# Hybrid decoder step with expert retrieval: gate-table zeros moved to earlier stages, V-row gathers interleaved with activation gathers, first block's coefficients in a buffer of their own

### What is the reference?

```python
def block(xb):                       # peer(h, w_q, sub_keys, u_tab, v_tab)
    q = (xb @ w_q).reshape(PEER_BLOCK, PEER_HEADS, 2, D_KEY // 2)
    s = jnp.einsum('thpc,pnc->thpn', q, sub_keys).astype(jnp.float32)
    sv, si = lax.top_k(s, PEER_TOPK)
    cand = (sv[:, :, 0, :, None] + sv[:, :, 1, None, :]).reshape(...)
    best, flat = lax.top_k(cand, PEER_TOPK)
    ...
    idx = i1 * N_KEYS + i2
    gate = jax.nn.softmax(best, axis=-1)
    act = jax.nn.gelu(jnp.einsum('thkd,td->thk', u_tab[idx], xb), approximate=False)
    return jnp.einsum('thk,thkd->td', gate * act, v_tab[idx])
```

### What was edited?

The four transfers that write zeros to the gate table are issued two in the HGRN stage and two in the RWKV preparation, instead of four in the solve. POOL gathers V's rows 0 and 1 before it waits for the activations, then 16 columns of activations, then, after the second block sum, each further row behind at most two columns (`acts_for`); VectorE adds the rows at steps 10 + 12j/7. Block 0's coefficients get a buffer of their own, `coef_0`, made of the first half of the first product with the gates, which VectorE now computes before the low halves of V blocks 0 and 1; ScalarE writes their high half before the last two GELUs. `sq14` moves into a used-up part of `hid`.

```diff
 HGRN stage, block.sync
                 sp.dma_start(sth[:], inp["state_h"]).then_inc(states_in, 16)
+                sp.wait_ge(g_clear, 1)
+                for n in range(0, 2):
+                    sp.dma_start(g_dram[32 * n:32 * n + 32].rearrange("b p t -> p b t"),
+                                 zero_g[:].unsqueeze(1).to_broadcast([P, 32, SEQ])).then_inc(g_zeroed, 16)
                 sp.wait_ge(st_ready, NCH)
 RWKV preparation, block.sync
                 sp.dma_start(lora[:], inp["lora"].rearrange("p (a f) -> p a f", a=2)).then_inc(lora_in, 16)
+                for n in range(2, 4):
+                    sp.dma_start(g_dram[32 * n:32 * n + 32].rearrange("b p t -> p b t"),
+                                 zero_g[:].unsqueeze(1).to_broadcast([P, 32, SEQ])).then_inc(g_zeroed, 16)
                 sp.wait_ge(sh_done, 2)
 solve, block.sync
-                sp.wait_ge(g_clear, 1)
-                for n in range(4):
-                    sp.dma_start(g_dram[32 * n:32 * n + 32].rearrange("b p t -> p b t"),
-                                 zero_g[:].unsqueeze(1).to_broadcast([P, 32, SEQ])).then_inc(g_zeroed, 16)
 retrieval
-        row_step = lambda j: 8 + 2 * j if j < 20 else 46 + 5 * (j - 19) // 3
+        row_step = lambda j: 10 + 12 * j // 7
+        acts_for = lambda r: min(64, 16 + min(2 * (r - 2), r + 5))
-        sq14 = big_mem.sb("sq14", [P, 16])
+        coef_0 = big_mem.sb("coef_0", [P, 2, TP], F32R)
 block.gpsimd
-                pool.wait_ge(idx_moved, 48)
-                for half in range(2):
-                    pool.wait_ge(hs_out[half], 16 * (NBLK // 16))
...
+                pool.wait_ge(idx_moved, 48)
+                for j in range(2):
+                    gather_v(j)
+                for half in range(2):
+                    pool.wait_ge(hs_out[half], 16 * (NBLK // 16))
                 for j in range(16):
                     gather_act(j)
-                for j in range(4):
-                    gather_v(j)
-                for j in range(16, 64):
-                    gather_act(j)
-                    if j >= 28 and j % 3 == 0:
-                        gather_v(4 + (j - 30) // 3)
-                for j in range(4 + (63 - 30) // 3 + 1, 64):
-                    gather_v(j)
+                pool.wait_ge(t_mm, V0 + 2)
+                for r in range(2, 64):
+                    for j in range(acts_for(r - 1) if r > 2 else 16, acts_for(r)):
+                        gather_act(j)
+                    gather_v(r)
 block.scalar
                 for n in range(V0 + 2):
-                    high(n)
+                    if n != V0:
+                        high(n)
...
+                    if n == V0 - 1:
+                        high(V0)
+                        act.wait_ge(g_used, 1)
+                        act.activation(coef_0[:, 0], hid[:, 0], ACT.Copy).then_inc(c0_hi, 1)
 block.tensor, block_sum(v)
-                    a_hi, a_lo = (t[k % 2][:, TP * (v % 2):TP * (v % 2) + TP] for t in (ch, cl))
+                    a_hi, a_lo = (coef_0[:, 0], coef_0[:, 1]) if v == 0 else (t[k % 2][:, TP * (v % 2):TP * (v % 2) + TP] for t in (ch, cl))
-                    pe.wait_ge(c_hi, k + 1)
+                    pe.wait_ge(c0_hi if v == 0 else c_hi, k + 1)
-                    pe.wait_ge(c_lo, k + 1)
+                    pe.wait_ge(c0_lo if v == 0 else c_lo, k + 1)
 block.vector
                 for n in range(lows[0], V0 + 2):
                     low(n)
-                gated(0)
+                    if n == V0 - 1:
+                        gated(0)
+                    if n == V0:
+                        dve.wait_ge(c0_hi, 1)
+                        dve.tensor_tensor(coef_0[:, 1], hid[:, 0], coef_0[:, 0], ALU.subtract).then_inc(c0_lo, 1)
```

More of the change, by code:

```diff
@@ L1603, in build_program @@
         acc_s = used_up(D)
-        both = used_up(TP)[:, 0:64]
+        both_and_rest = used_up(TP)
+        both, sq14 = both_and_rest[:, 0:64], both_and_rest[:, 64:80]
         x2 = used_up(3 * D).rearrange("p (i d) -> p i d", i=3)
@@ L1673, in build_program @@
         g_added, g_listed = ([sem(f"{n}{i}") for i in range(2)] for n in ("g_added", "g_listed"))
-        (raw_out, keys_in, t_hi, t_lo, t_mm, q_ready, s_full, s_ready, e_in, e_out, hs_done, low_dead, h_done,
+        (c0_hi, c0_lo, raw_out, keys_in, t_hi, t_lo, t_mm, q_ready, s_full, s_ready, e_in, e_out, hs_done, low_dead, h_done,
          idx_ready, idx_moved, gate_ready, tok_ready, coef_ready, s_added, both_ready, g_used, c_hi, c_lo,
          y_full14, y_sum, sq14d, rt14, rc14, y_done) = (sem(n) for n in (
-             "raw_out", "keys_in", "t_hi", "t_lo", "t_mm", "q_ready", "s_full", "s_ready", "e_in", "e_out", "hs_done",
+             "c0_hi", "c0_lo", "raw_out", "keys_in", "t_hi", "t_lo", "t_mm", "q_ready", "s_full", "s_ready", "e_in", "e_out", "hs_done",
              "low_dead", "h_done", "idx_ready", "idx_moved", "gate_ready", "tok_ready", "coef_ready", "s_added",
```

### What does the profiler show before the change?

How to read it: one execution, slowest core, us unless ns; L and a number is a source line. 1 busy time by engine, 2 the same in 40 slices (tenths; PEclk the granted TensorE clock), 3 DMA queues, 4 the chain that set the end, 5 groups by cost and what they waited for, 6 DMA issues and landing times.

```text
span 1374.8 us, 23966 instructions
## 1 busy us (share of the span) xinstructions
PE 1258.9 (92%) x9388; PEld 1101.2 (80%) x9388; DVE 957.9 (70%) x2085; ACT 629.1 (46%) x986; POOL 465.9 (34%) x434
## 2 busy tenths in 40 slices
PE   6999886657988799999999999999888989999997
PEld 5988753557843799999999999999876768888885
DVE  4466696721242366898899988986466779999996
ACT  4433215111111344676666766677533434444444
POOL 1030111001000000006777677776178853334320
PEclk9999767787579799999999999999999999999999
DMA  6432110493021433445555555545577899999993
GB/s 225 138 123 77 62 71 17 174 366 109 2 96 39 157 123 108 161 164 161 155 160 159 158 161 162 154 154 171 180 254 236 303 357 365 353 347 359 352 324 127
DMA packets 104575, 253.11 MB, mean 184 GB/s; under 512 B 18768, under 2 KB 51920, under 8 KB 103440
## 3 DMA queue, kind: packets, MB, share of 16 engines
q1 hardware_dynamic: 82704, 213.66, 45.9%
q0 software_dynamic: 19456, 33.74, 7.6%
q10 hardware_dynamic: 2304, 4.20, 0.8%
HBM read 224.16 MB, written 27.33 MB: 183 GB/s over the span
## 4 chain that ended last, share of the span: by engine, by line
PE 53%; POOL 7%; DVE 2%; issue 2%; ACT 1%; DMA 1%; ACTq 0%; DVEq 0%; POOLq 0%
PE ps L1893 18%; PE ps L1863 12%; PE ps L1867 12%; PE ps L1864 11%; POOL act_s L1752 6%; POOL rows_v L1758 1%; PE ps L1877 1%; DVE lo L1940 1%; DMA rows_v<-in_v,idx_v 1%; ACT hi L1778 0%; DVE hid L2041 0%; DMA hs_scratch<-rows_v 0%; DMA raw<-in_w_q 0%; ACT ps L1824 0%; ACT L1805 0%
## 5 line engine op out<-in xcount | busy, mean ns | idle before, releaser
L1778 ACT ACTIVATE hi<-raw 128x1024 fp32r<-128x1024 f32 x272 | 288.6, 1061 | 395.2 <-PE ps L1893 196.8
L1863 PE MATMUL ps<-xh,hi 128*128 128x320 f32 x1152 | 343.4, 312 | 6.5 <-ACT hi L1778 6.5
L1864 PE MATMUL ps<-xl,hi 128*128 128x320 f32 x1152 | 341.5, 310 | 0.0
L1744 POOL DMA_INDIRECT gate_scratch<-gring x256 | 249.2, 974 | 259.6 <-DVE rows_v L2054 175.2
L1940 DVE TENSOR_TENSOR lo<-raw,hi 128x1024 fp32r<-128x1024 f32 x152 | 185.7, 1222 | 88.2 <-ACT hi L1778 87.9
L1863 PEld LDWEIGHTS ps<-xh,hi 128*128 128x128 f32 x1152 | 217.3, 189 | 9.5 <-ACT hi L1778 6.8
L1864 PEld LDWEIGHTS ps<-xl,hi 128*128 128x128 f32 x1152 | 217.4, 189 | 0.0
L1867 PE MATMUL ps<-xh,lo 128*128 128x320 f32 x1152 | 193.4, 310 | 0.5 <-DVE lo L1940 0.4
L1940 DVE TENSOR_TENSOR lo<-ps,hi 128x1024 fp32r<-128x1024 f32 x120 | 146.9, 1224 | 59.9 <-ACT ps L1824 58.6
L1867 PEld LDWEIGHTS ps<-xh,lo 128*128 128x128 f32 x1152 | 175.6, 189 | 1.4 <-DVE lo L1940 1.3
L1893 PE MATMUL ps<-lo,xh 128*128 128x512 f32 x512 | 142.8, 401 | 15.5 <-DVE lo L1940 15.5
(11 more groups left out here) (370 smaller groups left out, 1617.6 us busy)
## 6 DMA issues: line engine op xcount, KB each, us to landing
raw<-in_uT SPq DMA_DIRECT2D x128, 512.0 KB, 3.4
raw<-in_v SPq DMA_DIRECT2D x128, 512.0 KB, 5.1
gate_scratch<-zero_g SPq DMA_DIRECT2D x4, 4096.0 KB, 29.5
gring<-gate_scratch SPq DMA_DIRECT2D x64, 256.0 KB, 5.6
wraw<-in_w_in SPq DMA_DIRECT2D x30, 512.0 KB, 3.3
raw<-in_w_q SPq DMA_DIRECT2D x16, 512.0 KB, 3.3
wo<-in_w_out SPq DMA_DIRECT2D x4, 1024.0 KB, 11.4
hs_scratch<-rows_v ACTq DMA_DIRECT2D x16, 256.0 KB
```

Source lines behind the costliest of these rows:

```text
L1744: pool.indirect_dma_start(g_rows, bass.IndirectOffsetOnAxis(ap=idx_g[:, i, j:j + 1], axis=0), gates[:, i, j:j + 1], None).then_inc(g_added ...
L1778: act.activation(wide(hi[n % 2]), wide(raw[n % 4]), ACT.Copy).then_inc(t_hi, 1)
L1863: pe.matmul(o, hi[n % 2][:, c], xh[:, c], start=c == 0, stop=False)
L1864: pe.matmul(o, hi[n % 2][:, c], xl[:, c], start=False, stop=False)
```

### How fast was the old version?

| | us |
|---|---|
| median of 3 runs | 1380.89 |
| lowest, highest | 1368.53, 1382.55 |
| the profiled execution's own time | 1377.41 |
| its span in the profile | 1374.8 |
| TensorE matmuls busy | 1258.9 (92%) |
| VectorE busy | 957.9 (70%) |
| ScalarE busy | 629.1 (46%) |
| GpSimd (POOL) busy | 465.9 (34%) |
| moved by DMA | 253.11 MB, mean 184 GB/s |

### What happened to the run time?

| | before | after |
|---|---|---|
| median, us | 1381.21 (4 runs, 1368.53 to 1382.55) | 1330.0 (4 runs, 1327.16 to 1331.47) |
| the profiled execution's span, us | 1374.8 | 1329.7 |
| TensorE matmuls busy, us | 1258.9 | 1229.8 |
| VectorE busy, us | 957.9 | 958.6 |

Where the span shrank can be read off SyncE's transfers, because each stage begins with one: `sth` the HGRN stage, `lora` the RWKV preparation, `ss` the solve, the RWKV states' output the end of the solve, the first `w_q` block the last stage (queries, U and V).

The account below looks back on a forecast made before the run. It took TensorE to bound the last stage from 1122 us on, and summed 1380.9 - 17 (row gathers) - 2 (block 0's coefficients) = 1362 us, with nothing for the zero writes; range 1348 to 1376 us in 8 of 10 cases.

Parts of the forecast that it names:

- The row gathers: Last stage: rows 0 and 1 issued before the activation gathers, the rest spread at 12/7 blocks a row; 17 us gained.
- the 26.3 us lost at the V stage's start: 986 to 1122 us: 480 matmuls take 136 us, at the later rate 109.7 us; the difference counts as lost.
- the 9 us: Last stage: part of the 26.3 us given back, because rows 3 to 8 would still be some microseconds late.
- Block 0's coefficients: Last stage's start: own coefficients shorten TensorE's 3.8 us idle, but the gate multiply waits for a transfer; 2 us gained.
- The zero writes: Solve: they held SyncE 42.9 us from 261 us, ended long before wanted, move to stages with slack; nothing counted.

### Why was the prediction too cautious?

**The row gathers (forecast 17 us of gain): the mechanism right, the size near it partly by luck.** The forecast said that VectorE's waits for gathered rows, in program order ahead of the low halves that TensorE needs, cost most of the 26.3 us lost at the V stage's start, and that 17 would come back, 9 being lost to rows that stay late. The rows do not stay late: their waits fell from 25.6 to 1.1 us, because a row with two activation gathers takes POOL 4.7 us and the loop now asks for one every 12/7 blocks, 4.7 us too. So the 9 us were taken off for something that did not happen. The forecast comes near all the same because something else cost about as much: in the changed kernel one V block lands late, and TensorE stops 7.1 us for it. From the V stage's first matmul to its last it took 379.9 us before and 361.3 after, 18.6 less. With the gathers' order and places changed alone the kernel took 1358.4 us beside 1378.6, and with the order alone 1346.3; in both traces the waits for rows are gone and the last stage takes 905 to 908 us, not 925 to 931. The cause is the order of issue: in the old one row 4 stood behind 15 activation gathers and was issued 26 us after row 3.

**Block 0's coefficients (forecast 2 us): of about that size.** The last stage is 3.1 us shorter on average with the buffer (903.0 and 904.2 us) than in the three kernels with the new order that lack it (905.2, 907.6, 907.2). The multiply with the gates does wait for its transfer, as forecast: 4.2 us. The medians, 1325.7 with and 1333.7 without, have overlapping intervals and settle no more than that.

**The zero writes (forecast: "I count nothing"): wrong, and the step that failed.** It was argued that the writes ended long before the table was wanted and that SyncE had time to issue them elsewhere. Both are true. What was not asked is what they did to their neighbours. While they were under way the DMA engines were full (362 GB/s, share 1.02), and TensorE's own instructions come by DMA too: 74 packets of 254 instructions. In the solve 127 matmuls with their weight loads last about 3 us at full clock, and in its first 66 us nearly every packet is waited for: while the writes flow packets start about 7 us apart, without them about 3.7. So the 1259th matmul of the solve was reached after 65.9 us before the change and after 43.3 in the changed kernel. Over eight profiles this part takes 61.5 to 65.9 us with all four writes in the solve, 52.9 with two of them, and 41.1 to 43.3 with none. The whole solve went from 128.5 to 98.9 us. With the writes alone moved it took 94.3 us, and the kernel 1361.2 beside 1378.6; with only half of them moved, 117.1 us.

**The main cause of the measured 51 us** is thus two causes of like size: transfers that filled the DMA engines beside a stage of small matmuls, which then waited for its instructions (22.6 us of the solve, less 5.7 that the HGRN stage now pays), and row gathers issued too late for an engine on whose order TensorE depended (21.6 us of the last stage, some 3 of them the coefficients' buffer). With 7.0 us more from the rest of the solve, which the next paragraph takes up, that makes the 45 us by which the two profiled executions differ. The HGRN stage's price has the same face: TensorE's stops for instructions there rose from 4.3 to 10.3 us. Over all profiles that stage takes 53.2 us on average with two of the writes and 50.1 without, 3.1 more.

**What stays open.** From the 1259th matmul to the solve's end the time goes with the granted clock, and what decides the clock was not found. This is the solve before the change, in three parts (columns: stretch in us and its length, busy time of TensorE, weight loads, VectorE, ScalarE, GpSimd, then granted clock, DMA share, GB/s):

```profile
257.70:300.00 42.30, 27.33 (x878) 25.73 (x879) 15.33 (x26) 5.97 (x10) 0.00 (x0) 0.88 1.02 362
300.00:325.00 25.00, 15.06 (x464) 14.40 (x465) 0.83 (x2) 5.11 (x10) 0.00 (x0) 0.65 0.83 275
325.00:386.20 61.20, 54.99 (x1200) 50.82 (x1196) 17.93 (x29) 6.69 (x15) 3.60 (x1) 0.61 0.01 3
```

A granted clock of 0.61, or of 0.66 in the last 31.7 us of the changed kernel's solve, is a stretch spent mostly at 1.2 GHz, the lower of the two levels. While the writes flowed the lower clock cost little, since the next packet set the pace: with only the gathers' order changed TensorE ran at 0.50 for 30 us there and still came to the 1259th matmul after 61.5 us. Behind it the clock does cost: the same matmuls, up to the solve's end, took 62.6, 64.5 and 52.0 us in the kernels with all four writes in the solve and 55.6, 52.8, 62.8 and 53.0 in those with none. The 52.0 are at a clock of 0.90; the 62.8, in the changed kernel without the coefficients' buffer, are at 0.50 in the last 37 us, after 20 us at 1.00 in which TensorE was busy for 17. So this part differs by 10 to 12 us among kernels of either kind, and the 7.0 us of it in the 29.6 are not shown to come from the change. The spread of the kernel before (1361 to 1387 us) may come from there. For the same reason the worth of the zero writes alone is known only loosely: 17 us by medians, 13 by the ratio (7 to 19), and about 19 by the first part of the solve (64.4 and 41.9 us on average) less the 3.1 us in the HGRN stage.

### What carries over to other kernels?

A bulk transfer that nobody waits for still has a price where it runs: look at what the engines do in that stretch, and put it beside few instructions, not beside hundreds of small matmuls whose instructions must come over the same DMA engines. Two of the four writes cost 0.4 us in the RWKV preparation (84 matmuls in 43 us), about 3 in the HGRN stage (640 in 50 us), and all four 22 us in the solve's first 1259 matmuls. Idle time that waits for no engine and no data ("issue"), at equal counts of instructions, is the sign of it. And when two streams of gathers share one queue, interleave them in the order and at the rate in which the consumer takes them; a batch of one stream in front of the other is paid by whatever stands behind the consumer in program order.

### What did the runs show of the hardware that was not expected?

- TensorE takes its instructions in packets of 16.4 KB, 127 matmuls with their loads. At 64x64 matmuls the crossing is visible even on quiet DMA engines (mostly 0.2 to 1.2 us), and takes 1.8 to 4.1 us when writes move 362 GB/s; loads that fill the engines do it too (up to 3.0 us in the solve's first 15 us, with no zero writes there). In the U stage, where 127 matmuls of 320 columns last 18.6 us (24 take 3.52 us), the trace has no idle time of that kind.
- The Trainium skill ("DMA: Bandwidth & Descriptors", section "Queues, rings and completion order") says that each DMA engine takes turns between its queues packet by packet. That would make a packet of instructions wait for packets of data ahead of it. The trace agrees as far as it goes: a packet of instructions takes about 1 us with the writes and without, and only starts later; no run here shows the turns themselves.
- In the changed kernel one V block lands late enough to stop TensorE for 7.1 us. All five profiles with the new order of gathers have such a stop (3.5, 3.5, 5.4, 7.1 and 7.3 us), and none of the three with the old order has it. It is a price of the new order that was not followed up.
